# Depthwise convolution from four shifted copies on TensorE, tokens loaded first, modulation on ScalarE, and a shorter ring of split weights

## The chip, the cores and the metric

The kernel runs on one core of one Trainium2 chip. The metric is the device time of one execution in microseconds (us). Engines are named as in the profile: PE is TensorE (PEld its weight loads), DVE is VectorE, ACT is ScalarE, POOL is GpSimd, SP is SyncE, which here only starts DMAs.

## The reference

Two layers of a diffusion backbone, for 256 latent tokens (x) and 256 context tokens (xc) of width 1024, all in float32. Each sub-layer is modulated by vectors that come from `silu(c) @ w_mod` (adaLN).

```python
for l in range(2):
    sh1x, sc1x, g1x, sh2x, sc2x, g2x = split(silu(c) @ w_mod[l] + b_mod[l], 6)   # c_ctx likewise
    h_x = rmsnorm(x, norm1_g[l]) * (1 + sc1x) + sh1x                             # h_c likewise
    u = h @ w_in[l]                    # 1024 -> rec 512, gate 512, values 512, gates 512
    r = dwconv(u_rec, conv_w, conv_b)  # 4 taps; then RG-LRU scans forward and backward
    lru = scans(r) * gelu(u_gate)
    g = u_values * sigmoid(u_gates)
    g = dwconv(g, dw_w, dw_b)          # depthwise, 31 taps, 512 channels, padding 15
    conf = silu(layernorm(g, ln_g, ln_b))
    x = x + g1x * (concat(lru, conf) @ w_out[l])
    # second half: dense SwiGLU (1024 -> 2816 -> 1024) for l = 0, top 2 of 8 experts for l = 1
return rmsnorm(x, final_g)
```

In layer 0 both streams go through everything, 512 columns; in layer 1 only the latent 256 columns need all but the recurrence.

## The kernel before

Activations stand transposed, channels on partitions and the 512 tokens along the free axis. All weights pass through as **units** of 1 MB (128 x 2048 words, eight blocks of 256 output columns), in an order that is written out in the list `UNITS`: eight adaLN units of layer 0, `("ad", 0, 0..7)`, held in the eight buffers `first_mod`; then for i = 0..7 `("win", 0, i)` and two more adaLN units; four `wout`; the dense FFN as pairs `f1`, `f3` in groups of 4, 4 and 3, each group followed by four `f2`, with an adaLN unit of layer 1, `("ad", 1, q)`, after every second unit at first and after each unit from the seventeenth on; then eight `win` and four `wout` of layer 1, and last the router and the experts, which have a loop of their own (lines from L1267 and L1636 in the profile).

A unit passes through four engines. SP loads it into `raw` (a ring of 3 buffers). For a split unit ACT copies it rounded into `w_hi` (`hi(u)`, L607), DVE subtracts to get `w_lo` (`lo(u)`, L929), and PE does three products (high times high, low times high, high times low), 48 matmuls of 512 columns (`chunk`, L1401). Both rings `w_hi` and `w_lo` have 3 buffers (`RING = 3`). For an adaLN unit of layer 0 there is no split: PE multiplies it by `silu(c)` in four 128x32 tiles (L1503). For one of layer 1, `lo(u)` is `mod_sums`: DVE sums it up in eight steps (L910, L913) and PE only adds over partitions (L1494).

Every engine has one program, a loop over `UNITS` in which it does its part of unit u. The work on a unit two places ahead is the first thing in an iteration:

```python
for u, (kind, a, i) in enumerate(UNITS):
    if u + 2 < NU:
        lo(u + 2)          # DVE, L1133; ACT has hi(u + 2) in the same place, L750
```

Behind it stand the engine's duties for unit u: for `f3` DVE multiplies the two halves of SwiGLU (`g_prod`, L1193), which ACT rounds (`g_hi`, L607) and POOL subtracts (`g_lo`, L583); for `f2` and `wout` DVE adds to the residual `x_t` (L1124, L1126); for `win` there are the recurrence's four-tap convolution (L1051, L1054), its gates on ACT (L697) and decays (L705 to L717), the scan inputs (L1061, L1064) and scans.

The norms: ACT squares x, PE sums over partitions (L1391), ACT takes the root (L668), DVE the reciprocal (L989), then for each of the eight 128-channel blocks k DVE scales (L1006) and modulates (L1021, L1023) into `h`, ACT rounds it to `h_hi`, and POOL subtracts to `h_lo` (L533), which PE's first product waits for.

The 31-tap convolution acts on `glu_pad`, in four chunks of 128 channels, and is shared by three engines: in layer 0 chunks 0 to 2 and in layer 1 chunks 0 and 1 on DVE (L1038, one instruction a tap), of chunk 0 a half on POOL (L551 to L556), and the rest on PE, one 128x128 diagonal matrix a tap (L1427), which POOL writes (`tap_diags`, L565, four buffers).

At the start ACT's queue loads the tokens and the table of positions `pos_t` (1 MB), SP's queue the eight `first_mod` units and then the parameter rows (L446) ahead of the first `win` units. PE transposes tokens (L1359) between the first four adaLN units, ACT squares between the next four.

Of the kernel before, what the change touches and what calls it, by code (L numbers as in the profile page):

```python
# [5 lines left out]
F32 = mybir.dt.float32  # L6
# [110 lines left out]
RING = 3  # L117
# [3 lines left out]
def dit_kernel(nc, x, c, ctx, c_ctx, w_mod, b_mod, norm1_g, norm2_g, w_in, w_out,  # L121
# [18 lines left out]
    K, _, _ = sb("shape_consts", [P, K_W])  # L140
# [9 lines left out]
    zeros, _, _ = sb("zeros", [P, UC], F32R)  # L150
# [11 lines left out]
    assert DIAGS * P + C <= 2 * T  # L162
# [3 lines left out]
    diag, _, _ = sb("tap_diags", [P, DIAGS, P], at=h32_at)  # L166
# [8 lines left out]
    glu, _, _ = sb("glu_pad", [P, KL, 2, GW])  # L175
# [5 lines left out]
    pv, _, _ = sb("pool_product", [P, C], at=h32_at + DIAGS * P * 4)  # L181
# [12 lines left out]
    first_at = [hH_at + i * UW * 4 for i in range(4)] + [e_ + i * UW * 4 for i in range(3)] + [wl2_at]  # L194
# [9 lines left out]
    for s in range(RING, NW):  # L204
# [38 lines left out]

    xs = nc.dram_tensor("x_by_slot", [(ITEMS + 1) * CAP, D], F32)
# [6 lines left out]
    B_GATE = (5, B_ST)  # L251

# [13 lines left out]
    e_full = [nc.alloc_semaphore(f"e_full{s}") for s in range(NR)]  # L266
    gathered = [nc.alloc_semaphore(f"gathered{t}") for t in range(2)]
# [12 lines left out]
    def tap(l, t, c_):  # L280
        return par[:, 2 * l + 1, t * KL + c_:t * KL + c_ + 1]
# [53 lines left out]

    def by_dve(unit):
# [44 lines left out]
    LN_STEPS = 2 * KL + 1  # L381
    DECAY_ALL = 3 * DEPTH
# [38 lines left out]
    ROW_PARTS = [(0, R_END), (2, R_END), (1, TAPS * KL), (3, TAPS * KL)]  # L421
# [3 lines left out]
    with block:  # L425
# [179 lines left out]
        def _(act):  # L605
# [1126 lines left out]
```

## Time and profile before

| quantity | value |
|---|---|
| median of 3 runs | 1843.8 us (1841.29 to 1844.97) |
| the profiled execution | 1841.9 us, of which 1840.0 us are the span of the trace |
| start to the first product of `win` 0 | 63.07 us |
| products of `win` 0, then the rest of layer 0's mixer | 63 to 328 us |
| dense FFN with 16 of the adaLN units | 356 to 728 us |
| layer 1: norm, mixer, output projection | 728 to 920 us |
| router and experts | 920 to 1840 us, DMA at 364 GB/s |

Times are from the start of the trace's span. The busy time of PE is modelled from pipelined matmuls, so what counts is its gaps: a stretch in which PE is busy for all of its length is bound by PE. PEclk is the clock that PE was granted, 1.00 being 2.4 GHz and 0.50 being 1.2 GHz. In a row of the timeline, "[4.81 <-PE bank L1401]" means that the engine stood idle for 4.81 us before the instruction and that a matmul of line 1401 released it.

### The profile page before, as it was taken

How to read it: one execution, taken by the hardware profiler on the slowest of the kernel's cores; microseconds unless marked ns; L12 is line 12 of the kernel's file. 1: busy time of each engine (PE TensorE's matmuls, PEld its weight loads, DVE VectorE, ACT ScalarE, POOL GpSimd, SP SyncE). 2: the span in 40 equal slices, each digit the busy share in tenths (PEclk: the TensorE clock that was granted, in tenths of full speed). 3: DMA queues.
4: the chain of work that ended last, by engine and by line, in shares of the span. 5: the costliest groups of instructions: out<-in, count | busy, mean ns of one | idle time of the engine just before them, and what ended most of it. 6: DMA issues, size and time to landing. Idle time of an engine off the chain costs nothing.

```text
span 1840.0 us, 21606 instructions
## 1 busy us (share of the span) xinstructions
PE 1654.1 (90%) x7803; PEld 1327.2 (72%) x7803; DVE 1354.2 (74%) x1409; ACT 991.2 (54%) x875; POOL 251.8 (14%) x317
## 2 busy tenths in 40 slices
PE   3777978799999999787759999999999999999993
PEld 2455546588788886655758888888888888888882
DVE  1688964755546666678349888888888889898985
ACT  0413743222122123358237777878787878787873
POOL 1292231210010010565220000000000000000000
PEclk8889988899999999789869999999999999999997
DMA  9344452463445555120069999999999999999995
GB/s 317 118 138 137 137 160 69 130 213 126 149 138 177 189 172 161 57 73 20 0 263 371 375 386 365 396 370 400 362 398 360 406 355 402 357 408 349 406 364 192
DMA packets 194836, 458.47 MB, mean 249 GB/s; under 512 B 9184, under 2 KB 101344, under 8 KB 194784
## 3 DMA queue, kind: packets, MB, share of 16 engines
q1 hardware_dynamic: 191456, 449.37, 66.9%
q0 software_dynamic: 1664, 5.24, 0.8%
q10 hardware_dynamic: 1664, 3.16, 0.6%
q8 instruction: 33, 0.54, 0.1%
q14 instruction: 19, 0.16, 0.0%
HBM read 441.49 MB, written 16.25 MB: 249 GB/s over the span
## 4 chain that ended last, share of the span: by engine, by line
issue 49%; PE 33%; DVE 8%; POOL 4%; ACT 3%; DMA 2%; ACTq 0%; POOLq 0%; DVEq 0%
PE bank L1401 26%; PE bank L1427 2%; DVE conv_out L1038 2%; DMA pos_t<-in_pos_t 2%; PE bank L1391 2%; DVE h L1023 1%; POOL tap_diags L565 1%; POOL pool_product L554 1%; POOL conv_out L556 1%; PE bank L1414 1%; DVE w_lo L929 1%; DVE rstd L989 1%; PE bank L1494 1%; DVE rec_conv L1054 1%; PE bank L1503 1%
## 5 line engine op out<-in xcount | busy, mean ns | idle before, releaser
L607 ACT ACTIVATE w_hi<-raw 128x2048 fp32r<-128x2048 f32 (+1 forms) x375 | 680.7, 1829 | 290.3 <-PE bank L1636 92.5
L1267 DVE TENSOR_TENSOR w_lo<-raw,w_hi 128x2048 fp32r<-128x2048 f32 (+1 forms) x317 | 678.9, 2168 | 98.8 <-ACT w_hi L607 98.7
L1401 PE MATMUL bank<-h_hi,w_hi 128*128 128x512 f32 (+1 forms) x736 | 293.1, 398 | 79.0 <-POOL h_lo L533 42.5
L1401 PE MATMUL bank<-h_hi,w_lo 128*128 128x512 f32 (+1 forms) x736 | 280.4, 381 | 0.0
L1401 PE MATMUL bank<-h_lo,w_hi 128*128 128x512 f32 (+1 forms) x736 | 279.7, 380 | 0.0
L1636 PE MATMUL bank<-w_hi,xe_hi 128*128 128x512 f32 x864 | 255.1, 377 | 1.5 <-DVE xe_lo L1299 1.5
L1636 PE MATMUL bank<-w_hi,xe_lo 128*128 128x512 f32 x864 | 252.6, 374 | 0.0
L1636 PE MATMUL bank<-w_lo,xe_hi 128*128 128x512 f32 x864 | 251.9, 373 | 0.0
L1401 PEld LDWEIGHTS bank<-h_hi,w_hi 128*128 128x128 f32 x736 | 146.8, 199 | 116.1 <-issue 40.1
L929 DVE TENSOR_TENSOR w_lo<-raw,w_hi 128x2048 fp32r<-128x2048 f32 (+1 forms) x58 | 132.0, 2283 | 64.8 <-ACT w_hi L607 64.8
L1636 PEld LDWEIGHTS bank<-w_hi,xe_lo 128*128 128x128 f32 x864 | 152.5, 188 | 29.1
L1636 PEld LDWEIGHTS bank<-w_lo,xe_hi 128*128 128x128 f32 x864 | 152.4, 188 | 29.3
L1636 PEld LDWEIGHTS bank<-w_hi,xe_hi 128*128 128x128 f32 x864 | 152.0, 189 | 29.3 <-issue 1.9
L1401 PEld LDWEIGHTS bank<-h_lo,w_hi 128*128 128x128 f32 x736 | 147.2, 200 | 27.9 <-issue 3.6
L1401 PEld LDWEIGHTS bank<-h_hi,w_lo 128*128 128x128 f32 x736 | 146.3, 199 | 25.2
L1653 PE MATMUL bank<-w_hi,e_g_hi 128*128 128x512 f32 x396 | 125.3, 398 | 0.0
L1653 PE MATMUL bank<-w_lo,e_g_hi 128*128 128x512 f32 x396 | 122.5, 390 | 0.0
L1653 PE MATMUL bank<-w_hi,e_g_lo 128*128 128x512 f32 x396 | 122.3, 390 | 0.0
L600 POOL DMA_INDIRECT y_gathered<-y_by_slot,dest x4 | 3.8, 960 | 860.4 <-DMA y_by_slot<-y_rows 859.4
L913 DVE SCALAR_TENSOR_TENSOR mod_sums<-raw,silu_c,mod_sums 128x256 f32<-128x256 f32 x224 | 104.4, 506 | 4.0
L1038 DVE SCALAR_TENSOR_TENSOR conv_out<-glu_pad,params_t,conv_out 128x256 f32<-128x256 f32 (+2 forms) x150 | 97.0, 647 | 4.8
L1653 PEld LDWEIGHTS bank<-w_hi,e_g_lo 128*128 128x128 f32 x396 | 74.3, 188 | 16.1
(205 smaller groups left out, 1813.9 us busy)
## 6 DMA issues: line engine op xcount, KB each, us to landing
raw<-in_moe_w SPq DMA_DIRECT2D x250, 1024.0 KB, 7.4
raw<-in_moe_w SPq DMA_DIRECT2D x72, 768.0 KB, 5.4
raw<-in_w_mod SPq DMA_DIRECT2D x40, 1024.0 KB, 6.0
raw<-in_ffn_w SPq DMA_DIRECT2D x30, 1024.0 KB, 5.4
raw<-in_w_in SPq DMA_DIRECT2D x16, 1024.0 KB, 5.6
first_mod<-in_w_mod SPq DMA_DIRECT2D x8, 1024.0 KB, 23.7
raw<-in_w_out SPq DMA_DIRECT2D x8, 1024.0 KB, 5.1
x_by_slot<-zeros SPq DMA_DIRECT2D x12, 512.0 KB, 7.2
```

The lines of the kernel that those rows point to most:

```text
L554: inc(nc.gpsimd.tensor_tensor(v_, g_, tap(l, t, c_).to_broadcast([P, C if l == 0 else C // 2]), ALU.mult), "pool_conv")
L556: inc(nc.gpsimd.tensor_tensor(o_, o_, v_, ALU.add), "pool_conv")
L607: return nc.scalar.activation(dst, src, ACT.Copy, scale=scale)
L913: ins = V.scalar_tensor_tensor(o_, w_, s_, o_, ALU.mult, ALU.add)
L929: inc(V.tensor_tensor(wl[s][:, 0:n], raw_of(u)[:, 0:n], wh[s][:, 0:n].bitcast(F32), ALU.subtract), "lo_done")
L1038: inc(V.scalar_tensor_tensor(o_, g_, tap(l, t, c_), o_, ALU.mult, ALU.add), "conv_step")
L1267: inc(V.tensor_tensor(wl[s][:, 0:n], raw[i % NR][:, 0:n], wh[s][:, 0:n].bitcast(F32), ALU.subtract), "e_lo")
L1391: inc(mm(bank[b_][:, 0:n], w, sq[:, st["sq"] % 2, 0:n], start=(k == 0), stop=(k == count - 1)), "sum_mm")
L1401: last = mm(dst, l_[:, w_], r_[:, k, sel], start=(n == 0), stop=(n == 3 * k_n - 1))
L1427: inc(mm(dst, diag[:, m_ % DIAGS, :], src, start=(t == 0), stop=(t == TAPS - 1)), "pe_conv")
L1636: last = mm(bank[banks[h]][:, 0:n_], l_[:, k, :], r_[:, z * w_ + h * 512:z * w_ + h * 512 + n_], start=(k == 0 and n == 0), stop=(k == KD ...
L1653: last = mm(bank[B_Y[h]][:, :], l_[:, c % 2, b, :], r_[:, z * D + h * 512:z * D + h * 512 + 512], start=(i == E_AT["w2", 0, 0] and z == 0 ...
```

## The change

- **Convolution.** Neither DVE nor POOL convolves. DVE writes `glu_pad` for two chunks at a time, POOL's queue sends them to `glu_rows` in DRAM and reads each back four times, shifted by 0 to 3 columns, into `glu_by_taps`: for each group of 32 channels four copies stand in four blocks of 32 partitions. One matmul with a 128x32 stationary tile then does four taps of 32 channels, four groups fill the 128 output partitions, and eight such quads make 32 taps (one is zero). DVE builds all the stationary tiles of a chunk in one instruction of 1024 columns (`tap_diags`) and adds the bias at the end (`conv_out`). The order of the chunks is in `CONV_AFTER`.
- **Start.** SP's queue loads tokens and a smaller `pos_t` (the half that repeats is loaded once, 64 columns) ahead of the `first_mod` units; the parameter rows move to POOL's queue. PE transposes all tokens and sums the squares before the adaLN units.
- **Norm.** ACT modulates (`scale` and `bias` of one activation, two for a block, L638 of the new kernel) and rounds; DVE subtracts (`low`), POOL does nothing there.
- **Split weights.** `w_hi` and `w_lo` have 2 buffers (`RING_W = 2`), which makes room for the copies. `hi(u + 2)` and `lo(u + 2)` move from the start of the iteration to its end.

```diff
-POOL_CHUNK, DVE_CHUNKS, PE_CHUNKS = 0, ((0, 1, 2), (0, 1)), ((3,), (2, 3))
-DIAGS = 4
-DVE_ITEMS = (5, 10)
-PE_TAPS = (3, 8)
-PE_FROM = (5, 4)
+QUADS, GROUPS, GC = 8, 4, 32
+CONV_AFTER = ({2: 0, 3: 1, 5: 2, 6: 3}, {3: 0, 4: 1, 6: 2, 7: 3})
...
-RING = 3
+RING, RING_W = 3, 2
...
+            for t in range(2):
+                inc(sp.dma_start(xrow[:, t, :], ctx[0, t * P:(t + 1) * P, :]), "x_in", 16)
+                inc(sp.dma_start(xrow[:, 2 + t, :], tokens_in[0, t * P:(t + 1) * P, :]), "x_in", 16)
+            pos_rows = pos_t.rearrange("(k p) n -> p k n", p=P)
+            inc(sp.dma_start(pos[:, 0:KD // 2, :], pos_rows[:, 0:KD // 2, :]), "pos_in", 16)
+            inc(sp.dma_start(pos[:, KD // 2:KD, 0:GRID], pos_rows[:, KD // 2:KD, 0:GRID]), "pos_in", 16)
...
+            def shift_copies(l, pair):
+
+                some = slice(0, 2) if l == 0 else slice(1, 2)
+                n0 = 0 if l == 0 else GW
+                for h in range(2):
+                    c_ = 2 * pair + h
+                    pool.wait_ge(sem["glu_done"], KL * l + c_ + 1)
+                    pool.wait_ge(sem["pad_zero"], 4 * (l + 1))
+                    inc(pool.dma_start(gs[l, c_, :, n0:2 * GW].rearrange("p (s n) -> p s n", n=GW), glu[:, h, some, :]), "glu_out", 16)
+                pool.wait_ge(sem["glu_out"], 32 * (2 * l + pair + 1))
+                for h in range(2):
+                    c_ = 2 * pair + h
+                    if 2 * l + pair >= 1:
+                        pool.wait_ge(sem["pe_conv"], KL * l + c_ - 1)
+                    for j in range(GROUPS):
+                        src = gs[l, c_, :, :].rearrange("(g c) n -> c g n", c=GC)[:, :, n0 + j:2 * GW]
+                        pool.dma_start(g4[GC * j:GC * j + GC, h, :, n0:2 * GW - j], src).then_inc(taps_in[h], 16)
...
-                before = SPLIT.index(u) - RING
-                if before >= -1:
-                    act.wait_ge(sem["mm_done"], USED[SPLIT[before]] if before >= 0 else MM[("ad", 0, KD - 1)])
+                before = SPLIT.index(u) - RING_W
+                if before >= 0:
+                    act.wait_ge(sem["mm_done"], USED[SPLIT[before]])
...
+            def modulate(l, which):
+
+                sh = 0 if which == 1 else 3 * KD
+                act.wait_ge(sem["amp_done"], AMP[(l, which)])
+                for k in range(KD):
+                    m_ = cnt["h32"]
+                    act.wait_ge(sem["scaled"], cnt["scaled"] + 1)
+                    if m_ >= 2:
+                        act.wait_ge(sem["hL_done"], m_ - 1)
+                    for v_, half in ((1, slice(0, C)), (0, slice(C, T))):
+                        ins = nc.scalar.activation(h32[:, m_ % 2, half], norm_t[:, (0, 1, 3)[k % 3], half], ACT.Identity,
+                                                   scale=amp[:, k, v_:v_ + 1], bias=mt[l][:, sh + k, v_:v_ + 1])
+                        inc(ins, "h32_done" if v_ == 0 else "ctx_done")
+                    cnt["scaled"] += 1
+                    round_h(hH[:, k, :], slice(0, T))
...
-            hi(0)
-            hi(1)
             for u, (kind, a, i) in enumerate(UNITS):
-                if u + 2 < NU:
-                    hi(u + 2)
-                if kind == "ad" and a == 0 and KD // 2 <= i < KD:
-                    x_squares(0, 1, 0, range(2 * i - KD, 2 * i - KD + 2))
+                if u == 0:
+                    norm_root(0, 1, 0)
...
+                if u + 2 < NU:
+                    hi(u + 2)
...
+            def low(dst, n_sel):
+
+                m_ = state["low"]
+                dve.wait_ge(sem["hH_done"], m_ + 1)
+                hi_ = hH[:, dst, n_sel].bitcast(F32)
+                inc(V.tensor_tensor(hL[:, dst, n_sel], h32[:, m_ % 2, n_sel], hi_, ALU.subtract), "hL_done")
+                state["low"] += 1
...
+            def tap_diags(l, c_):
+
+                if KL * l + c_ >= 2:
+                    dve.wait_ge(sem["pe_conv"], KL * l + c_ - 1)
+                shape = [P, QUADS, GROUPS, GC]
+                inc(V.tensor_tensor(td[:, c_ % 2, :, :, :], mask32[:, :].unsqueeze(1).unsqueeze(1).to_broadcast(shape),
+                                    taps_of(l, c_).unsqueeze(3).to_broadcast(shape), ALU.mult), "td_done")
...
             for u, (kind, a, i) in enumerate(UNITS):
-                if u + 2 < NU:
-                    lo(u + 2)
...
+                if u + 2 < NU:
+                    lo(u + 2)
...
+            def conv(l, c_):
+
+                m_ = KL * l + c_
+                pe.wait_ge(sem["td_done"], m_ + 1)
+                pe.wait_ge(taps_in[c_ % 2], 64 * (m_ // 2 + 1))
+                if m_:
+                    pe.wait_ge(sem["pe_conv_out"], m_)
+                for q in range(QUADS):
+                    for g in range(GROUPS):
+                        dst = bank[B_CONV][GC * g:GC * g + GC, 0:T if l == 0 else C]
+                        if l == 0:
+                            dst = dst.rearrange("p (s n) -> p s n", s=2)
+                            src = g4[:, c_ % 2, g, :].rearrange("p (s n) -> p s n", s=2)[:, :, 4 * q:4 * q + C]
+                        else:
+                            src = g4[:, c_ % 2, g, GW + 4 * q:GW + 4 * q + C]
+                        last = mm(dst, td[:, c_ % 2, q, g, :], src, start=(q == 0), stop=(q == QUADS - 1))
+                inc(last, "pe_conv")
```

Order on DVE in the FFN, at the fourth pair of the second group, then the first `f2` units; line 1193 is `g_prod`, 910 and 913 the sums of an adaLN unit, 929 `w_lo`, 1124 and 1126 the residual. The kernel before:

```order
L929 TENSOR_TENSOR w_lo_70<-raw_62,w_hi_67 128x2048
L1193 TENSOR_TENSOR g_prod<-silu_out,bank 128x512 x2
L910 TENSOR_SCALAR mod_sums<-raw_63,silu_c 128x256
L913 SCALAR_TENSOR_TENSOR mod_sums<-raw_63,silu_c,mod_sums 128x256 x7
L929 TENSOR_TENSOR w_lo_68<-raw_64,w_hi_65 128x2048
L1124 SCALAR_TENSOR_TENSOR x_t<-bank,mod_t_52,x_t 128x256
L1126 SCALAR_TENSOR_TENSOR x_t<-bank,mod_t_52,x_t 128x256
L1124 SCALAR_TENSOR_TENSOR x_t<-bank,mod_t_52,x_t 128x256
L1126 SCALAR_TENSOR_TENSOR x_t<-bank,mod_t_52,x_t 128x256
L910 TENSOR_SCALAR mod_sums<-raw_62,silu_c 128x256
L913 SCALAR_TENSOR_TENSOR mod_sums<-raw_62,silu_c,mod_sums 128x256 x7
L929 TENSOR_TENSOR w_lo_69<-raw_63,w_hi_66 128x2048
```

The same place in the changed kernel, where 1186 is `g_prod`, 888 and 891 the sums, 907 `w_lo`, 1117 and 1119 the residual:

```order
L907 TENSOR_TENSOR w_lo_69<-raw_64,w_hi_67 128x2048
L888 TENSOR_SCALAR mod_sums<-raw_65,silu_c 128x256
L891 SCALAR_TENSOR_TENSOR mod_sums<-raw_65,silu_c,mod_sums 128x256 x7
L1186 TENSOR_TENSOR g_prod<-silu_out,bank 128x512 x2
L907 TENSOR_TENSOR w_lo_68<-raw_63,w_hi_66 128x2048
L888 TENSOR_SCALAR mod_sums<-raw_64,silu_c 128x256
L891 SCALAR_TENSOR_TENSOR mod_sums<-raw_64,silu_c,mod_sums 128x256 x7
L1117 SCALAR_TENSOR_TENSOR x_t<-bank,mod_t_52,x_t 128x256
L1119 SCALAR_TENSOR_TENSOR x_t<-bank,mod_t_52,x_t 128x256
L1117 SCALAR_TENSOR_TENSOR x_t<-bank,mod_t_52,x_t 128x256
L1119 SCALAR_TENSOR_TENSOR x_t<-bank,mod_t_52,x_t 128x256
L907 TENSOR_TENSOR w_lo_69<-raw_65,w_hi_67 128x2048
```

The `w_lo` that stood ahead of `g_prod` and of the residual rows stands behind them now.

Order on ACT at the third of the recurrence's four groups in layer 0, where 607 is a rounding copy, 697 a sigmoid, and 705 to 717 the decays and the root. The kernel before:

```order
L697 ACTIVATE rec_gate<-bank,params_t 128x512 x2
L791 ACT_TABLE_LOAD
L791 ACTIVATE gelu_gate<-bank 128x512
L607 ACTIVATE w_hi_66<-raw_62 128x2048
L697 ACT_TABLE_LOAD
L697 ACTIVATE in_gate<-bank,params_t 128x512 x2
L705 ACT_TABLE_LOAD
L705 ACTIVATE decay_a<-rec_gate,decay_rate 128x512 x2
L709 ACTIVATE rec_gate<-rec_gate,decay_rate 128x512 x2
L714 ACTIVATE root<-decay_a 128x512 x2
L717 ACT_TABLE_LOAD
L717 ACTIVATE root<-root 128x512 x2
```

The same place in the changed kernel (570 is the rounding copy, 668 the sigmoid, 676 to 688 the decays and the root):

```order
L668 ACTIVATE rec_gate<-bank,params_t 128x512 x2
L761 ACT_TABLE_LOAD
L761 ACTIVATE gelu_gate<-bank 128x512
L668 ACT_TABLE_LOAD
L668 ACTIVATE in_gate<-bank,params_t 128x512 x2
L676 ACT_TABLE_LOAD
L676 ACTIVATE decay_a<-rec_gate,decay_rate 128x512 x2
L680 ACTIVATE rec_gate<-rec_gate,decay_rate 128x512 x2
L685 ACTIVATE root<-decay_a 128x512 x2
L688 ACT_TABLE_LOAD
L688 ACTIVATE root<-root 128x512 x2
L570 ACTIVATE w_hi_67<-raw_63 128x2048
```

`w_hi` stood between the two sigmoid stages and now stands behind the whole chain of decays and root.

## Rows read from the trace of the kernel before

**Rows 1.** The page: busy us, share of the span and instructions of each engine.

```profile
PE 1654.1 (90%) x7803; PEld 1327.2 (72%) x7803; DVE 1354.2 (74%) x1409; ACT 991.2 (54%) x875; POOL 251.8 (14%) x317
```

**Rows 2.** Windows: length, busy of PE, PEld, DVE, ACT, POOL, PEclk, DMA share, GB/s.

```profile
0.00:63.00 63.00, 26.98 (x189) 14.30 (x189) 16.82 (x34) 11.85 (x19) 8.99 (x17) 0.88 0.80 267
63.00:79.00 16.00, 14.49 (x48) 10.65 (x48) 12.14 (x22) 6.09 (x9) 9.14 (x7) 0.82 0.01 2
79.00:244.00 165.00, 136.62 (x692) 89.67 (x690) 142.13 (x201) 75.99 (x93) 73.18 (x91) 0.95 0.42 143
356.00:728.00 372.00, 369.97 (x1670) 304.01 (x1670) 214.83 (x344) 88.40 (x82) 28.55 (x22) 1.00 0.52 170
743.00:759.00 16.00, 12.76 (x50) 10.99 (x51) 11.86 (x21) 6.03 (x10) 9.10 (x7) 0.50 0.00 1
759.00:882.00 123.00, 101.89 (x494) 77.29 (x492) 89.16 (x130) 70.96 (x84) 74.32 (x123) 0.93 0.16 52
920.00:1840.00 920.00, 872.25 (x4192) 731.80 (x4191) 777.69 (x535) 673.88 (x499) 14.74 (x16) 0.97 0.96 364
```

**Rows 3.** Waits, 79 to 244 us: total, times, longest.

```profile
PE bank L1401 <- DVE w_lo L929: 28.0, 5, 10.5
```

**Rows 4.** Waits, 759 to 905 us.

```profile
PE bank L1414 <- DVE rec_conv L1054: 9.2, 2, 8.2
```

**Rows 5.** Waits, 0 to 63 us.

```profile
DVE x_t L938 <- DMA pos_t<-in_pos_t: 28.2, 1, 28.2
```

**Rows 6.** DMA issues, 0 to 60 us: KB each, median us to landing.

```profile
first_mod<-in_w_mod SPq DMA_DIRECT2D x8, 1024.0 KB, 23.7
```

**Rows 7.** Timeline at the start: start us, us, engine, instruction, [idle before].

```profile
48.14 1.07 PE L1503 MATMUL bank<-first_mod,silu_c_cols 128*32 128x256 f32 x16
55.56 3.35 DVE L989 RECIPROCAL rstd<-rstd 128x512 f32<-128x512 f32 x1
63.07 0.77 PE L1401 MATMUL bank<-h_hi,w_hi 128*128 128x512 f32 x1 [8.31 <-POOL h_lo L533]
```

**Rows 8.** Timeline of the norm ahead of layer 1's mixer.

```profile
741.37 1.30 POOL L533 TENSOR_TENSOR h_lo<-h,h_hi 128x512 fp32r<-128x512 f32 x1 [48.04 <-ACT h_hi L607]
741.15 0.41 DVE L1021 TENSOR_SCALAR h<-norm_tmp,norm_scale,mod_t 128x256 f32<-128x256 f32 x1
741.47 1.35 DVE L1023 TENSOR_SCALAR h<-norm_tmp,norm_scale,mod_t 128x256 f32<-128x256 f32 x1
```

**Rows 9.** Groups of instructions, 79 to 244 us: busy, mean ns, idle before.

```profile
L1427 PE MATMUL bank<-glu_pad,tap_diags 128*128 128x512 f32 x54 | 25.4, 605 | 0.0
L1038 DVE SCALAR_TENSOR_TENSOR conv_out<-glu_pad,params_t,conv_out 128x512 f32<-128x512 f32 x58 | 44.0, 759 | 1.8
```

**Rows 10.** Timeline of ACT at a decay chain.

```profile
141.94 1.28 ACT L705 ACT_TABLE_LOAD   x1
149.79 0.37 ACT L607 ACTIVATE mod_rows<-bank 128x256 f32<-128x256 f32 x1
```

**Rows 11.** Timeline of the FFN, from an `f3` past an adaLN unit.

```profile
551.98 0.69 DVE L1193 TENSOR_TENSOR g_prod<-silu_out,bank 128x512 f32<-128x512 f32 x1 [4.81 <-PE bank L1401]
552.15 0.48 PE L1401 MATMUL bank<-h_hi,w_hi 128*128 128x512 f32 x1
552.70 0.63 ACT L607 ACTIVATE g_hi<-g_prod 128x512 fp32r<-128x512 f32 x1 [4.87 <-DVE g_prod L1193]
553.24 1.90 ACT L607 ACTIVATE w_hi<-raw 128x2048 fp32r<-128x2048 f32 x1
557.52 2.28 DVE L929 TENSOR_TENSOR w_lo<-raw,w_hi 128x2048 fp32r<-128x2048 f32 x1
```

**Rows 12.** Timeline of the FFN, from an `f2` past an adaLN unit.

```profile
597.81 0.48 DVE L1124 SCALAR_TENSOR_TENSOR x_t<-bank,mod_t,x_t 128x256 f32<-128x256 f32 x1 [3.20 <-PE bank L1401]
597.97 0.48 PE L1401 MATMUL bank<-g_hi,w_hi 128*128 128x512 f32 x1
```

**Rows 13.** Timeline of PE at layer 1's LayerNorm sums.

```profile
886.58 2.93 PE L1452 MATMUL bank<-conv_out,shape_consts 128*128 128x256 f32 x6 [4.74 <-DVE conv_out L1038]
```

More of the change, by code:

```diff
@@ L153, in dit_kernel @@
     wh0_at = place["at"]
-    wh = [sb(f"w_hi{s}", [P, UW], F32R)[0] for s in range(RING)]
-    wl = [sb(f"w_lo{s}", [P, UW], F32R)[0] for s in range(RING)]
+    wh = [sb(f"w_hi{s}", [P, UW], F32R)[0] for s in range(RING_W)]
+    wl = [sb(f"w_lo{s}", [P, UW], F32R)[0] for s in range(RING_W)]
     scratch = place["at"]
-    wl2_at = scratch - UW * 4
     gate_r, nb_at, _ = sb("decay_a", [P, 2, T])
@@ L203, in dit_kernel @@
         raw.append(t)
-    for s in range(RING, NW):
+    for s in range(RING_W, NW):
         t, _, e_ = sb(f"w_hi{s}", [P, UW], F32R, at=e_)
@@ L334, in lru_at, with convs, conv_outs @@
         return found
+    def convs(u):
+        return [(l, c_) for l in range(DEPTH) for i, c_ in CONV_AFTER[l].items() if AT[("win", l, i)] == u]
+    def conv_outs(u):
+        return [(l, c_) for l in range(DEPTH) for i, c_ in CONV_AFTER[l].items()
+                if min(AT[("win", l, i)] + (2, 1)[l], AT[("wout", l, 0)]) == u]
     def by_dve(unit):
@@ L569, in _ @@
             for l in range(DEPTH):
-                full = side(l, "x")
-                conv(l)
-                diagonals(l)
+                for pair in range(2):
+                    shift_copies(l, pair)
                 if l == 0:
@@ L575, in _ @@
                     load_block_diag(1)
-                for k in range(KD):
-                    low(hL[:, k, cols(full)], hH[:, k, cols(full)], cols(full))
-                if l == 0:
-                    norm_low(0)
                     for j in range(2 * sum(FFN_GROUPS)):
@@ L885, in _ @@
             V = nc.vector
-            state = dict(step=0, h32=0, mod=0, norm=0, scaled=0)
+            state = dict(step=0, h32=0, mod=0, low=0)
             def step(ins):
@@ new lines, in low, with norm @@
+            def low(dst, n_sel):
[4 more added lines that the diff above has]
+                state["low"] += 1
+            def norm(l, which):
+                def scaled(k):
+                    two = norm_t[:, (0, 1, 3)[k % 3], :].rearrange("p (s n) -> p s n", s=2)
+                    inc(V.tensor_tensor(two, xT[:, :, k, :], rstd[:, :].rearrange("p (s n) -> p s n", s=2), ALU.mult), "scaled")
+                if (l, which) == (0, 1):
+                    inverse_root(l, which, 0)
+                    scaled(0)
+                    scaled(1)
+                    amplitudes(l, which)
+                else:
+                    amplitudes(l, which)
+                    inverse_root(l, which, 0)
+                    scaled(0)
+                    scaled(1)
+                for k in range(KD):
+                    if k + 2 < KD:
+                        scaled(k + 2)
+                    low(k, slice(0, T))
+                state["h32"] += KD
@@ new lines, in last_norm @@
+            def last_norm():
+                amplitudes(1, 2)
+                inverse_root(1, 2, 1)
+                dve.wait_ge(sem["amp_done"], AMP[(1, 2)])
+                for k in range(KD):
+                    t_ = norm_t[:, (0, 1, 3)[k % 3], 0:C]
+                    if k >= 3:
+                        dve.wait_ge(sem["fT_done"], k - 2)
+                    inc(V.tensor_tensor(t_, xT[:, 1, k, :], rstd[:, 0:C], ALU.mult), "scaled")
+                    dve.wait_ge(sem["scaled"], 3 * KD + k + 1)
+                    inc(V.tensor_scalar(fT[:, k, :], t_, amp[:, k, 0:1], mt[1][:, 3 * KD + k, 0:1], ALU.mult, ALU.add), "fT_done")
@@ L1118, in mix @@
                     inc(V.tensor_tensor(sel(c_), sel(c_), two(rstd[:, 0:w]), ALU.mult), "ln_step")
+                for c_ in range(KL):
+                    low(KL + c_, n)
                 state["h32"] += KL
@@ L1466, in mix @@
                 pe.wait_ge(sem["hL_done"], HL[("mix", l)])
+            tokens(range(KD))
+            sums(T, KD, ones)
             for u, (kind, a, i) in enumerate(UNITS):
```

313 lines of the change are left out of this document (107 added, 206 removed).

## The prediction

> **What bounds the kernel now.** I began with the page's engine line [rows 1]: PE is busy for 1654 of 1840 us, the other engines for less. The share says little by itself, so I read stretch by stretch [rows 2]. From 920 us the experts run at a DMA share of 0.96 and 364 GB/s; the change touches nothing there, so I take 0 for it. From 356 to 728 us the FFN has PE busy for 369.97 of 372 us at full clock: whatever delays PE there is paid in full. In the mixer of layer 0 (79 to 244 us) PE is busy for 136.6 of 165 us and DVE for 142.1; PE's one large wait is 28.0 us in five pieces, for `w_lo` on DVE [rows 3]. Layer 1 (759 to 882 us) has 101.9 of 123 us, with 9.2 us in wait for the recurrence's convolution on DVE [rows 4]. At the start the path is tokens (28.2 us for the table of positions [rows 5]), squares, norm, with the first product at 63.07 us [rows 7]. So the freed DVE and POOL time counts in the start and the mixers, and the new order counts in the FFN.
>
> **Start: -8 us.** The path becomes the last `first_mod` unit, then amplitudes, modulation. Before, the eight units land in a median of 23.7 us from issue [rows 6], and behind them the parameter rows hold SP's queue. With the tokens (2 MB) and some 0.6 MB of positions ahead, and 8 MB of units behind them at 400 GB/s or so (an estimate; the mean over the first 63 us is 267 [rows 2]), the last unit lands near 38 us and `win` 0 near 43 us. Then come `w_hi` 1.90 and `w_lo` 2.28 [rows 11], which stands ahead of the reciprocal on DVE, the reciprocal 3.35 [rows 7], two scalings 1.3, amplitudes 0.65, and ACT's modulation and rounding with DVE's low part, together 2.1: 43 + 4.2 + 3.35 + 4.05 is 54.6, say 55, against 63.07. Bounds: 51 to 58, by `win` 0 landing at 40.5 to 46.
>
> **First products: -2 us.** Before, `h_lo` takes 1.30 us on POOL and while it runs the modulation on DVE takes 1.35 instead of 0.41 us [rows 8]. That makes 2.2 us a block; on ACT a block would take two activations and a rounding, 1.4 (an estimate from 0.63 us for 512 columns [rows 11]). In layer 0 PE is busy for 14.5 of the 16 us anyway, at clock 0.82 [rows 2], so only 2 come back. The Trainium skill, "GPSIMD Engine Reference", specifications, says that GpSimd shares its SBUF interfaces with VectorE and that they contend for certain DVE instructions. The trace agrees, 0.41 against 1.35 us; by that rule too the loss goes when POOL falls silent.
>
> **Mixer of layer 0: +5 us, the least certain term.** PE's 31 taps for one chunk cost 25.4 us for the 54 records in this stretch [rows 9]. An fp32 matmul leaves two records, so that is 0.94 us a tap. Afterwards each of four chunks takes 8 quads. If the four 128x32 tiles of a quad run side by side, a quad costs what one tap does: 32 x 0.94 = 30 us, +5 at the most. That they do: in the adaLN product 16 records, eight fp32 matmuls of 256 columns, take 1.07 us [rows 7], so 0.27 us for one of 512 columns and 1.07 for four; by this price 32 quads are 34 us, +9; I take +5. Of 28.0 us of waits, what becomes? The DVE convolution was ahead of `w_lo` (0.759 us x 58 [rows 9]) and goes. But `w_hi` now stands behind ACT's chain of decays, 7.85 us from its table load to its end [rows 10], and `w_lo` behind the scan inputs, the recurrence and the four-tap convolution, and all of these behind the matmuls of unit u itself. Walking each engine's order with durations of this trace, I get waits of 4.9 (`win` 1), 7 (`win` 2, where the decay rates of layer 1 stand ahead of `w_lo`), 4.3, 2.4, 3.2 and 5.1 us for `win` 4 to 7: 27 us, against 28. So no gain from waits, -1, and with one more unsure us for the loads of copies +5 in all. Bounds: -20 (if most of the new waits hide) to +20.
>
> **Mix and norm after it: -5 us.** Eight low parts of 1.30 us on POOL become DVE instructions of about 0.68 us: 8 x 0.62 = 5. The norm ahead of the FFN gains as much, and loses it, since eight sums of an adaLN unit, for `("ad", 1, 0)`, stand ahead of its reciprocal: 0.
>
> **FFN: +47 us, plus 2 for the clock.** Where an `f3` is followed by an adaLN unit, PE goes straight on to the unit behind, whose weights are now split only after the `f3` is done. Before, PE starts at 552.15, 0.17 us after `g_prod` began [rows 11]. Now `g_prod` 0.69, `g_hi` (from 552.70 to 553.24), `w_hi` 1.90 and `w_lo` 2.28 stand in line: 551.98 + 0.72 + 0.54 + 1.90 + 2.28 is 557.42, with 0.08 for the semaphore 557.50, so 5.35 us of empty PE. In the order that happens after pairs 3 and 4 of the second group and after all three of the third, the last with a shorter unit (4.5): 4 x 5.35 + 4.5 = 25.9. Where an `f2` is followed by an adaLN unit, the two residual instructions of 0.48 [rows 12] and `w_lo` are in line: 597.81 + 0.48 x 2 + 0.08 + 2.28 = 601.13 against 597.97, 3.2 us. There are four such places, two of 2.8, one of 2.7 and one of 0.9: 22.0, less 0.85 of a gap that is there already. Sum 47. The cover that hid this, the split two units ahead, is exactly what has gone. Two neighbouring split units without an adaLN unit between them keep 11.3 us of PE time as cover, against 4.2 for the split, and cost nothing. What a gap does to the clock the rows show only at the far end: after 8 us of idle PE, at 743 us, it was granted 0.50, that is 1.2 GHz [rows 2]. Gaps of 3 to 5 us may cost nothing or about 1 us each; I add 2, bounds 0 to 8. Low bound of the term: if DVE's residual and `w_lo` went faster than before, 40; if my places are counted wrongly by a third, 32.
>
> **Layer 1: -17 us.** Its norm before: 16 us for 12.76 us of PE at clock 0.50 [rows 2], first low part late by POOL. The 3.2 idle us go, the chain ahead is 2 to 3 us shorter, and a denser PE is granted its clock sooner, 2: -8. Its mixer: the wait of 4.74 us for the convolution's end ahead of the LayerNorm [rows 13] goes, of the 9.2 us [rows 4] perhaps half comes back, since DVE has less to do: -9, bounds -18 and 0.
>
> **Switching tile shapes.** PE now goes between 128x128 and 128x32 tiles eight times for the convolution. The row [rows 7] has 16 such records in 1.07 us between two other products, without a pause that I could price; so I put 0. The Trainium skill, "TensorEngine Tiling (Array Packing)", section on tiling modes, speaks against the change here: changing the mode drains TensorE. By rows, a drain of one tap's length (0.94 us) on entering and one on leaving, for each of eight chunks, would be 15 us; that is a rival below.
>
> **Sum.** -8 - 2 + 5 - 5 + 0 + 47 + 2 - 8 - 9 = +22, +0.5 for the tail of layer 1 and +0.5 for POOL's slower issue of DMAs: +23. From the profiled execution, 1841.9, that is 1865; that execution is 1.9 us under the median of the runs, 1843.8.
>
> **Rivals.**
> *The freed engines win (faster).* The 28.0 us of waits in layer 0 vanish (-20 in place of +5) and the FFN's gaps are only the `w_lo` part, because ACT and DVE have the rest done early: 47 falls to 24. Then 1841.9 - 8 - 2 - 20 - 5 + 24 - 17 = 1814 at the best, and about 1835 if only one of the two holds. It decides once the gaps of the FFN stay under about 24 us with the mixer as I walked it. For it: DVE loses 44.0 us on one chunk pair alone [rows 9]. Against it: PE is at 369.97 of 372 in the FFN, and `w_lo` there waits for `g_prod`, which waits for PE. Chance 0.12.
> *The tiles don't run side by side.* 32 matmuls a chunk at 0.94 are 30 us instead of 7.5, over eight chunks (half as long in layer 1) +135: 1998. The adaLN row speaks against it. Chance 0.04.
> *Copies come late.* A chunk goes to DRAM and back by POOL's queue; if each of four pairs waits 4 us more than walked, +16: 1881. Chance 0.12.
> *The clock falls in the gaps.* Ten gaps at 1 us, and more in the mixers: +8 to 12, 1875. Chance 0.12.
> *A pause at each change of tile shape* (1.9 us for each of eight chunks, if the change of shape costs two taps' length): +15, 1880. Chance 0.05.
> *No change within 0.2%* (3.7 us, about what a measurement here can tell): 0.05. *My sum*: 0.50.
>
> **The numbers.** 1865. The bounds of the mixers (-25 and +20) and of the start make 1846 to 1880, which holds my sum and most of the late copies and the clock. Its own range is 1855 to 1875. Faster 0.13, same 0.06, slower 0.81.
>
> **What the new profile would show.** PE in the FFN has some thirteen gaps that add up to 45 to 50 us, released by `w_lo`, of 5.3 us after an `f3` and about 3 after an `f2`; nothing between units that follow each other. The first product starts at 55 us. A quad takes 0.9 to 1.1 us. Waits for `w_lo` in layer 0's mixer still add up to 20 to 30 us. The prediction is wrong if those gaps are missing or if the mixer of layer 0 is over 20 us shorter.

## The result: 2.8% slower, 1894 against 1843 us

The changed kernel takes 1894.13 us in the median of 4 runs (1892.67 to 1897.21), the kernel before 1843.14 (1841.29 to 1844.97). The ratio is 1.0279, with a 95% interval of 1.0261 to 1.0297. The forecast of 1865 us had the sign, and not the size: the time lies outside the range of 1846 to 1880. The profiled execution has a span of 1895.4 us, 55.4 more than before.

The engine line of the changed kernel's page answers to [rows 1]:

```profile
PE 1667.2 (88%) x8191; PEld 1332.8 (70%) x8191; DVE 1244.7 (66%) x1262; ACT 1015.8 (54%) x923; POOL 88.2 (5%) x126
```

DVE lost 110 us of work and POOL 164, PE gained 13, and the span still grew. The windows show where; they answer to those of [rows 2] (length, busy of PE, PEld, DVE, ACT, POOL, PEclk, DMA share, GB/s), shifted to the same places in the program:

```profile
0.00:54.00 54.00, 24.77 (x252) 14.68 (x252) 15.93 (x35) 14.30 (x23) 19.70 (x40) 0.90 0.89 304
54.00:69.00 15.00, 14.84 (x80) 10.59 (x80) 7.76 (x16) 14.18 (x25) 0.00 (x0) 0.91 0.00 1
69.00:236.00 167.00, 141.79 (x818) 91.98 (x819) 64.87 (x113) 62.70 (x75) 11.04 (x20) 0.90 0.56 168
356.00:797.00 441.00, 394.00 (x1659) 320.99 (x1658) 215.53 (x343) 87.43 (x83) 28.63 (x22) 0.93 0.46 144
828.00:938.00 110.00, 83.89 (x594) 59.89 (x592) 61.12 (x76) 68.77 (x82) 11.04 (x20) 0.87 0.33 94
975.00:1895.00 920.00, 874.35 (x4188) 732.43 (x4186) 778.26 (x535) 673.73 (x498) 12.87 (x16) 0.97 0.96 364
```

The FFN is the row from 356 us on. It lasts 441 us where it lasted 372 [rows 2]: PE is idle for 47 us of it instead of 2, and busy for 394 instead of 370 with the same matmuls. The second difference, 24 us, is the clock, 0.93 instead of 1.00. Between fixed points of PE's program, before and after:

| from, to | before | after | difference | forecast |
|---|---|---|---|---|
| start, first product of layer 0 | 63.07 | 53.88 | -9.2 | -8 |
| to the first output projection | 201.2 | 211.2 | +10.0 | +3 |
| to the first product of the FFN | 75.5 | 75.1 | -0.4 | -5 |
| to the first product of layer 1 | 403.1 | 471.3 | +68.2 | about +47 |
| to the second part of layer 1's output projection | 160.1 | 145.3 | -14.8 | about -15 |
| to the end | 937.1 | 938.7 | +1.6 | +1 |

The timeline of the changed kernel behind the fourth pair of the second group shows one of the large gaps; PEld rows are left out, and it answers to [rows 11]:

```profile
558.92 0.50 PE L1493 MATMUL bank<-shape_consts,mod_sums 128*128 128x1 f32 x4
559.12 0.69 DVE L1186 TENSOR_TENSOR g_prod<-silu_out,bank 128x512 f32<-128x512 f32 x1 [4.81 <-PE bank L1398]
559.85 0.63 ACT L570 ACTIVATE g_hi<-g_prod 128x512 fp32r<-128x512 f32 x1 [4.86 <-DVE g_prod L1186]
560.38 3.69 ACT L570 ACTIVATE w_hi<-raw 128x2048 fp32r<-128x2048 f32 x2
...
562.31 2.29 DVE L907 TENSOR_TENSOR w_lo<-raw,w_hi 128x2048 fp32r<-128x2048 f32 x1 [2.50 <-ACT w_hi L570]
...
564.65 0.79 PE L1398 MATMUL bank<-h_hi,w_hi 128*128 128x512 f32 x1 [5.23 <-DVE w_lo L907]
...
565.25 0.63 PE L1398 MATMUL bank<-h_lo,w_hi 128*128 128x512 f32 x1
565.67 0.63 PE L1398 MATMUL bank<-h_hi,w_lo 128*128 128x512 f32 x1
```

The four instructions stand in line as forecast, 5.23 us of empty PE against 5.35. But read the last rows too: the next matmul starts 0.43 us after the one ahead, where at full clock it is 0.23. PE came back from the gap at half clock. A window on just that stretch, and one behind it:

```profile
564.60:572.00 7.40, 7.35 (x23) 5.86 (x24) 6.53 (x11) 0.00 (x0) 0.00 (x0) 0.72 0.76 235
572.00:589.00 17.00, 17.00 (x77) 14.00 (x76) 3.76 (x8) 1.83 (x3) 1.29 (x1) 1.00 0.44 146
```

At 0.72 for 7.4 us, 2.1 us are lost; then the clock is 1.00 again until the next gap. The gap behind an `f2`, which answers to [rows 12]:

```profile
611.87 0.50 PE L1398 MATMUL bank<-g_hi,w_hi 128*128 128x512 f32 x1 [3.17 <-DVE w_lo L907]
```

Here the clock falls a little later: five matmuls start 0.23 us apart, and from 613.13 us on eight start 0.43 us apart. There are thirteen such gaps, at the thirteen places that the prediction had counted in the order; the shortest, 0.70 us, has no slow matmuls behind it.

In layer 0's mixer the waits for `w_lo` answer to [rows 3], and the convolution of a chunk is a single row. First the waits from 69 to 236 us, then PE's timeline at the first chunk:

```profile
PE bank L1398 <- DVE w_lo L907: 25.4, 6, 6.9
```

```profile
109.53 7.08 PE L1428 MATMUL bank<-glu_by_taps,tap_diags 128*32 128x512 f32 x64
116.42 1.91 PE L1502 MATMUL bank<-raw,silu_c_cols 128*32 128x256 f32 x32
```

PE's whole convolution in layer 0, before (one chunk of four, 31 taps) and after (all four):

```profile
L1427 PE MATMUL bank<-glu_pad,tap_diags 128*128 128x512 f32 x62 | 31.7, 651 | 0.0
L1428 PE MATMUL bank<-glu_by_taps,tap_diags 128*32 128x512 f32 x256 | 28.3, 594 | 0.0
```

In layer 1, before (two chunks) and after (four):

```profile
L1427 PE MATMUL bank<-glu_pad,tap_diags 128*128 128x256 f32 x124 | 32.4, 401 | 5.4 <-POOL tap_diags L565 4.5
L1428 PE MATMUL bank<-glu_by_taps,tap_diags 128*32 128x256 f32 x256 | 14.8, 384 | 0.0
```

At the end of layer 0's mixer PE waits for the rows of an adaLN unit, and in layer 1 for the last chunk of the convolution. First the two waits of the kernel before, then those of the changed kernel:

```profile
PE bank L1382 <- ACT mod_rows L607: 2.8, 1, 2.8
PE bank L1452 <- DVE conv_out L1038: 4.7, 1, 4.7
```

```profile
PE bank L1379 <- ACT mod_rows L570: 9.6, 1, 9.6
PE bank L1448 <- DVE conv_out L1035: 9.6, 1, 9.6
```

### The profile page after: what moved, and what is told of

It is laid out like the page before. It is cut to its first block, busy times and chain, and to the rows that moved or that the text cites. A ratio compares the mean times of both kernels' runs of the same rounds, so it can differ in the third digit from the quotient of the medians.

```text
span 1895.4 us, 22062 instructions
## 1 busy us (share of the span) xinstructions
PE 1667.2 (88%) x8191; PEld 1332.8 (70%) x8191; DVE 1244.7 (66%) x1262; ACT 1015.8 (54%) x923; POOL 88.2 (5%) x126
## 4 chain that ended last, share of the span: by engine, by line
issue 47%; PE 7%; ACT 3%; DVE 3%; POOL 0%; DMA 0%; POOLq 0%; ACTq 0%; DVEq 0%
PE bank L1398 5%; PE bank L1388 0%; ACT h L638 0%; DVE rec_conv L1051 0%; DVE w_lo L907 0%; PE bank L1411 0%; PE bank L1428 0%; POOL x_by_slot L558 0%; PE bank L1568 0%; ACT w_hi L570 0%; DMA y_gathered<-y_by_slot,dest 0%; ACT L668 0%; DVE rstd L963 0%; ACT L761 0%; ACT decay_a L676 0%
## 5 line engine op out<-in xcount | busy, mean ns | idle before, releaser
L1398 PE MATMUL bank<-h_hi,w_hi 128*128 128x512 f32 (+1 forms) x736 | 297.5, 404 | 96.1 <-DVE w_lo L907 45.7
L1398 PE MATMUL bank<-h_hi,w_lo 128*128 128x512 f32 (+1 forms) x736 | 285.1, 387 | 0.0
L1398 PE MATMUL bank<-h_lo,w_hi 128*128 128x512 f32 (+1 forms) x736 | 284.8, 387 | 0.0
L1398 PE MATMUL bank<-g_hi,w_hi 128*128 128x512 f32 x176 | 77.0, 438 | 27.2 <-DVE w_lo L907 27.2
L1186 DVE TENSOR_TENSOR g_prod<-silu_out,bank 128x512 f32<-128x512 f32 x22 | 15.1, 688 | 109.9 <-PE bank L1398 109.9
```

The costliest lines, as they stand in the source:

```text
L1186: inc(V.tensor_tensor(gt[:, j % 2, :], sg[:, j % 4, :], bank[2 + h][:, :], ALU.mult), "g_prod")
L1398: last = mm(dst, l_[:, w_], r_[:, k, sel], start=(n == 0), stop=(n == 3 * k_n - 1))
```

## Experiments

All ran in rounds beside the kernel before, whose median in these rounds was 1843.6, 1842.6 and 1842.9 us.

**1. The early split back in the FFN alone.**

```diff
+    def ahead(u):
+        return u + 2 < NU and UNITS[u + 2][0] != "ad" and UNITS[u + 1][0] == "ad" and UNITS[u][0] in ("f3", "f2")
...
+                if ahead(u):
+                    hi(u + 2)
...
-                if u + 2 < NU:
+                if u + 2 < NU and not ahead(u):
                     hi(u + 2)
```

These are the lines of ACT's loop; DVE's loop has `lo(u + 2)` in the same two places.

> The changed kernel, with one thing altered: in the FFN, where a unit f3 or f2 is followed by an adaLN unit, the split (w_hi on ACT, w_lo on DVE) of the unit behind it stands at the start of the iteration again, not at its end. Ring of 2 kept. Theory A (the order alone makes the FFN slow, and each gap of PE costs its own length and then about 2 us of lowered clock): the twelve gaps, 45 us, and the lowered clock behind them, 27 us, go; 1894 - 70 = about 1825, below the kernel before (1843), and PE granted 1.00 in the FFN. Rival B (the clock in the FFN is lower for another reason, so that only the gaps come back): about 1850. Rival C (with 2 buffers the early split waits for its buffer): no change, about 1890.

Measured: 1822.88 us (1822.20 to 1825.68), ratio 0.9893 (0.9876 to 0.9909), 71 us less than the changed kernel. Its FFN in a window:

```profile
356.00:728.00 372.00, 369.92 (x1664) 303.07 (x1662) 220.92 (x345) 88.01 (x84) 28.67 (x22) 1.00 0.54 171
```

That is the row of the kernel before, to a tenth of a microsecond, with two buffers in place of three. Theory A holds, and the shorter ring costs nothing in the FFN: what cost 70 us is the place of two calls.

**2. The gaps filled with work.**

```diff
                     inc(last, "mt_mm")
+                    fill = {"f3": 22, "f2": 11}.get(UNITS[u - 1][0], 0)
+                    for f_ in range(fill if u + 1 < NU and UNITS[u + 1][0] in ("f1", "f2") else 0):
+                        mm(bank[5][:, :], hH[:, f_ % KD, 0:P], hH[:, f_ % KD, :], start=True, stop=True)
```

> The changed kernel, with idle PE time in the FFN filled: after the sums of an adaLN unit that follows an f3, 22 extra matmuls of 512 columns into a bank that nothing reads, after an f2 11 of them. The waits for w_lo stay as they are; only PE is busy in them. Theory A (idleness lowers the granted clock, about 2 us lost behind each gap): the lowered clock goes, 1894 - 20 to 27 = 1868 to 1874. Rival B (the clock is lower for another reason, or matmuls after a wait for w_lo are slow by themselves): 1894 or a little more, since 22 x 0.23 = 5.0 us and 11 x 0.23 = 2.5 us just fit in the gaps.

Measured: 1873.14 us (1872.44 to 1877.20), ratio 1.0168 (1.0151 to 1.0185), 21 us less than the changed kernel, for doing more. The stretch of its FFN:

```profile
356.00:797.00 441.00, 427.32 (x1890) 345.46 (x1888) 229.28 (x362) 101.13 (x105) 28.71 (x22) 0.98 0.46 146
```

The clock is 0.98 where it was 0.93, and in the part ahead of layer 1's norm, with all the places that were filled, it is 1.00:

```profile
356.00:770.00 414.00, 410.57 (x1835) 334.53 (x1834) 212.85 (x341) 85.83 (x80) 28.71 (x22) 1.00 0.48 151
```

The order of the split was left as it is, so the 21 us are the price of PE's being idle, paid after the gap. This separates the two parts of the FFN's loss: 45 us of gaps and some 21 to 24 us of clock.

**3. The kernel before with the late split.** Three buffers, convolution on three engines, only the calls moved, on ACT as shown and on DVE likewise.

```diff
 for u, (kind, a, i) in enumerate(UNITS):
-    if u + 2 < NU:
-        hi(u + 2)
     ...
+    if u + 2 < NU:
+        hi(u + 2)
```

> The kernel before, with one thing altered: the split of the unit two ahead stands at the end of each iteration on ACT and on DVE, as in the changed kernel; three buffers, the convolution, the start and the norms stay. Theory A (the order is the cause): FFN longer by 65 to 70 us as in the changed kernel, and the mixers longer too since DVE still convolves there: 1843 + 70 to 100. Rival (the shorter ring is the cause): no more than 10 us slower.

Measured: 1948.51 us (1944.12 to 1950.17), ratio 1.0563 (1.0545 to 1.0581): 105 us slower than before, a little beyond what I expected. Its FFN, on a stretch 4 us longer than the one above:

```profile
391.00:836.00 445.00, 397.48 (x1677) 323.63 (x1677) 217.83 (x344) 96.16 (x89) 30.75 (x24) 0.93 0.45 143
```

The same loss, in a kernel that shares nothing else with the change: from the first product of the FFN to the first of layer 1 it takes 471.6 us, the changed kernel 471.3. The rest of the loss, 38 us in the profiled execution, falls in layer 0 between the first product and the FFN; the start is 0.9 us longer, and what follows the FFN is no longer at all. Most of the 38 us are waits for `w_lo`, 58.4 us here (60 to 391 us) against 28.0 before:

```profile
PE bank L1401 <- DVE w_lo L929: 58.4, 7, 14.7
```

With the same late split and no convolution on DVE the changed kernel waits only 25.4 us, which fits DVE's convolution being in the way; no run moves that alone. So the late split costs 105 us without the rest of the change, and the changed kernel is 54 us below that.

**4. The early split wherever an adaLN unit stands ahead of the split one.** In layer 0's input projection too, not only in the FFN; elsewhere the late split stays.

```diff
+        return u + 2 < NU and UNITS[u + 2][0] != "ad" and UNITS[u + 1][0] == "ad" and UNITS[u][0] != "ad" or u + 2 < NU and UNITS[u + 2][0] == "win" and UNITS[u + 2][2] and UNITS[u + 1][0] == "ad"
```

> As the early split in the FFN, and in the input projection of layer 0 too: there the split of the next win unit stands at the start of the first adaLN unit's iteration, ahead of the gate sigmoids and decays on ACT and of the scan inputs, recurrence and four-tap convolution on DVE, the place it had in the kernel before. Theory A: of the 25 us of waits for w_lo in layer 0's mixer and of 15 us of lowered clock behind them at least half goes: 15 to 35 us less than the run with the early split in the FFN alone. Rival B: what stood behind w_hi and w_lo (gates, recurrence) is late instead, and the mix waits for it: within 5 us of that run.

Measured: 1803.33 us (1802.43 to 1803.92), ratio 0.9783 (0.9766 to 0.9799): 19.5 us less than with the FFN alone, 2.2% faster than the kernel before. The waits and windows of its mixer (66 to 220 us, where the changed kernel took 167):

```profile
PE bank L1406 <- DVE w_lo L913: 9.4, 4, 2.9
```

```profile
66.00:220.00 154.00, 139.71 (x895) 89.39 (x893) 66.03 (x115) 70.77 (x87) 15.31 (x28) 0.98 0.61 186
```

The waits fell from 25.4 to 9.4 us and the clock rose from 0.90 to 0.98. Theory A holds: gates and recurrence, which now stand behind the split, did not make the mix later by as much. The waits at the end of the mixer stay about as they were, 9.55 us for the adaLN rows and 8.40 us ahead of the output projection (8.26 in the changed kernel).

**5. One quad of eight.** Leaves out 28 of 32 taps of each convolution.

```diff
-                for q in range(QUADS):
+                for q in range(1):
```

> The kernel with the early split everywhere (1803 us), with seven of the eight quads of every convolution left out on TensorE, so that only 4 of 32 taps are computed; the change of tile shape, the copies and the biases stay. It prices the convolution on PE and tells the change of shape apart. Theory A (a quad of four 128x32 tiles costs 0.88 us in layer 0, 64 records in 7.07 us, about half in layer 1, and the change of shape nothing): 7 x 4 x 0.88 = 24.8 us less PE work in layer 0 and about 12 in layer 1; where it is off PE's path waits for w_lo take its place, so 15 to 37 us faster, 1766 to 1788. Rival B (the change of shape, which stays in, is most of the price): under 10 us faster.

Measured: 1776.67 us (1774.26 to 1779.25), ratio 0.9641 (0.9625 to 0.9658), 27 us less than experiment 4. That is inside what the quads' own time allows (15 to 37 us). The change of tile shape stays in this run, so the time alone does not price it. Its trace does: one quad, and what PE did just ahead of it and starts just behind it:

```profile
119.92 1.88 PE L1419 MATMUL bank<-rec_conv,block_diag 128*128 128x512 f32 x4
121.73 1.06 PE L1436 MATMUL bank<-glu_by_taps,tap_diags 128*32 128x512 f32 x8
122.61 1.69 PE L1510 MATMUL bank<-raw,silu_c_cols 128*32 128x256 f32 x28
```

Eight quads take 7.08 us, so each of the other seven adds 0.86 us, and the one alone takes 1.06, of which 0.88 pass until the next product starts. The four 128x128 matmuls start 0.43 us apart, and the quad starts 1.81 us after the first of them, where four such steps are 1.72. That leaves about 0.1 us for the change of shape.

**6. Work ahead of the norms' first products.** `fill` adds 16, 14, 14, 10 and 10 fp32 matmuls of 256 columns.

```diff
+            def fill(n):
+                for _ in range(n):
+                    mm(bank[5][:, 0:2 * P], K[:, K_ID:K_ID + P], K[:, K_ID:K_ID + 2 * P], start=True, stop=True)
```

> The kernel with the early split everywhere (1803 us), with extra fp32 matmuls of 256 columns into a bank that nothing reads, ahead of the first products of the norms (16, 14, 14) and of the output projections (10 each), so that PE is busy for 5 to 8 of the 8 to 10 us in which it waits there. Nothing waits less. Theory A (idleness lowers the granted clock): the 2 to 3 us lost behind each of five gaps go in part, 5 to 12 us faster, 1791 to 1798. Rival B (the clock after these gaps is set otherwise, or the extra matmuls overrun the gaps): 1803 or more.

Measured: 1801.35 us (1800.50 to 1804.27), ratio 0.9779 (0.9762 to 0.9795). The clock over the whole span rose; the first line is experiment 4, the second this one:

```profile
core 0: 1800.6 us, clock 0.954
```

```profile
core 0: 1798.7 us, clock 0.962
```

2 us less in the median, and the intervals overlap with experiment 4: not told apart from nothing, and short of the 5 to 12 us that theory A gave. The work ahead of the output projection missed its aim, since in layer 0 a gap of 7.42 us without work still lay ahead of it, with PE at half clock behind:

```profile
242.69 0.76 PE L1406 MATMUL bank<-h_hi,w_hi 128*128 128x512 f32 x1 [7.42 <-issue]
243.25 0.63 PE L1406 MATMUL bank<-h_lo,w_hi 128*128 128x512 f32 x1
243.68 0.63 PE L1406 MATMUL bank<-h_hi,w_lo 128*128 128x512 f32 x1
```

**7. The adaLN sums ahead of the last residual instructions.**

```diff
-        return u + 2 < NU and UNITS[u + 2][0] != "ad" and ...
+        return u + 2 < NU and UNITS[u + 2] == ("ad", 1, 0) or u + 2 < NU and UNITS[u + 2][0] != "ad" and ...
```

> The kernel with the early split everywhere (1803 us), with one more piece put back early: the sums of the adaLN unit that follows the first f1, 6.2 us on DVE, stand ahead of the last residual instructions and not between them and the norm's reciprocal. Theory A (they hold up the norm ahead of the FFN): its trace had the reciprocal at 311.7 where the root would let it go at about 309.3, so 2 to 3 us faster, 1800 to 1801. Rival B (the root on ACT comes last anyway): no change.

Measured: 1800.84 us (1800.22 to 1805.27), ratio 0.9769 (0.9753 to 0.9786). The median is where theory A put it, but the intervals overlap with experiment 4, so the time does not tell it apart from no change. The trace does show the step: DVE's reciprocal is now released by ACT's root, and PE's wait ahead of the FFN's first product is 7.54 us where it was 10.08 in experiment 4:

```profile
313.58 3.35 DVE L969 RECIPROCAL rstd<-rstd 128x512 f32<-128x512 f32 x1 [2.35 <-ACT rstd L630]
```

```profile
320.37 0.77 PE L1406 MATMUL bank<-h_hi,w_hi 128*128 128x512 f32 x1 [7.54 <-DVE h_lo L986]
```

**8. The bias ahead of the last scans.**

```diff
                 if kind == "wout" and i == 0:
+                    for l, c_ in conv_outs(u):
+                        conv_out(l, c_)
                     for l, c_ in lru_at(u, 1 if a else 2):
...
-                for l_, c_ in conv_outs(AT[("wout", l, 0)]):
-                    conv_out(l_, c_)
```

> The kernel with the early split everywhere (1803 us), with DVE adding the bias of the last convolution chunk ahead of the last scans, not behind them, so that PE can sum for the LayerNorm while DVE scans. In layer 1 PE waits 9.9 us for this. Theory A: the sums leave the path, 2 to 5 us faster, 1798 to 1801. Rival B (the product of scan and gate, which stands behind the scans, holds the output projection as long): within 1 us.

Measured: 1805.31 us (1802.38 to 1806.75), ratio 0.9794 (0.9778 to 0.9811). That is 2 us above experiment 4 in the median, with intervals that overlap, so no gain: rival B. PE's timeline in layer 1 has the sums right behind the last convolution now, and the waits of experiment 4, 9.94 us ahead of the last sums and 2.23 behind them, have become one of 12.18 behind them:

```profile
837.71 1.99 PE L1456 MATMUL bank<-conv_out,shape_consts 128*128 128x256 f32 x8
851.88 0.55 PE L1406 MATMUL bank<-h_hi,w_hi 128*128 128x256 f32 x1 [12.18 <-issue]
```

**9. Experiments 6 (the three norms only) and 7 together.**

> The two additions that helped, put together on the kernel with the early split everywhere (1803 us): the adaLN sums ahead of the last residual instructions, and the extra matmuls ahead of the three norms' first products only. If the two are independent, the 2.5 us of the one and the 2 us of the other add up: 1799, with 1797 to 1801. If the extra matmuls now overrun the shorter gap ahead of the FFN, 1801 or more.

Measured over five rounds: 1802.37 us (1800.28 to 1805.35), ratio 0.9779 (0.9766 to 0.9793). The 1799 us of two gains added up did not come: the intervals of experiments 6, 7 and 9 all overlap with that of experiment 4, and none of them is shown to gain anything. The version to keep is that of experiment 4, which has the fewest lines.

## Why the prediction was wrong, step by step

- **"Plus 2 for the clock", "bounds 0 to 8"**: this is the term that failed. The FFN's clock costs 24 us by PE's busy time and 21 us by experiment 2; behind each of the twelve gaps over 2 us, 1.3 to 2.7 us are lost, behind gaps of 2.95 us as much as behind those of 5.23. I had put 0 to 1 us on a gap. The trace of the kernel before allowed a wider range: in layer 0's mixer waits of 2.95 us (at 84.07) and 3.80 us (at 145.71) were followed by no matmul at half clock, waits of 10.51 and 9.15 us by ten or eleven, some 2.4 us lost each. Thirteen gaps at 0 to 2.4 us are 0 to 31 us, not 0 to 8. With 24 in place of 2 the sum is 45 of the 55.4 us between the two profiled executions (51 by the medians); the other ten are in layer 0's mixer (+7.0 beyond the forecast) and behind it (+4.6), less 1.2 at the start. The rival with the clock named the mechanism and priced it, mixers included, at about a third.
- **FFN, +47**: right, mechanism and size. The thirteen waits for `w_lo` add up to 45.8 us, 5.23 where 5.35 was forecast, 2.95 to 3.17 where it was 3.2.
- **Start, -8**: measured -9.2, right in its steps: `w_lo` at 43.89 and the reciprocal at 46.10 stand as forecast, ahead of ACT's modulation.
- **First products and mixer of layer 0, +3**: measured +10.0, by parts of which the forecast had some with the wrong sign. The waits for `w_lo` were forecast at 27 us and are 25.4, in six pieces, each close to the one forecast. PE's convolution was forecast to cost 5 us more and costs 3.4 less, 28.3 against 31.7: the 25.4 us of [rows 9] hold 54 of the chunk's 62 records, and a quad costs 0.885 us and not a tap's 0.94. Two things were missing. One is the clock, 0.90 in this stretch against 0.95 [rows 2]: behind the six waits 8 to 14 matmuls start 0.43 us apart, 1.7 to 2.9 us lost each and 14 together, against 5 behind the waits of the kernel before. The other is the end of the mixer. ACT writes the rows of an adaLN unit behind its chain of decays, in both kernels; PE had the last taps of its convolution to do meanwhile and waited 2.80 us, and now has none and waits 9.55. The wait ahead of the output projection's first product grew too, from 6.52 to 8.26 us.
- **Mix and norm behind it, -5**: measured -0.4. The low parts did become cheaper, 0.69 us on DVE, but PE's wait inside the output projection only fell from 6.59 to 5.72 us, and the one ahead of the FFN's first product rose from 8.35 to 10.34. Experiment 7 shows 2.5 us of the latter to be the adaLN sums ahead of the reciprocal.
- **Layer 1, -17**: measured -14.8, close by luck in its larger half. To the first recurrence it is 6.5 us shorter (forecast -8, and for the reason given: PEclk is 0.79 where it was 0.50). Behind it, it is 8.3 us shorter (forecast -9), but not for the reason given: both waits that were to go or to halve grew, the one for the convolution's end from 4.7 to 9.6 us and those for `rec_conv` from 9.2 to 12.1. What paid is a term that the sum did not have, PE's own convolution, 14.8 us where it was 32.4, and its waits for POOL's diagonal matrices, 4.5 us, which are gone.
- **The rivals.** That the freed engines win is wrong for the changed kernel. It is right for the rest of the change: with the split early again (experiment 4), it is 2.2% faster than before. The copies are not late: PE's one wait for them in experiment 4 is 2.1 us. By the Trainium skill, "TensorEngine Tiling (Array Packing)", section on tiling modes, changing the mode drains TensorE; in this case's traces hardly anything of it can be seen: a convolution starts at 109.53 us, while the records of the products ahead of it still run (from 109.10 for 0.51 us), and by the starts in experiment 5's trace about 0.1 us is left for a change, where that rival had 1.9 us for each chunk.

## What to carry to other kernels

When work that prepares a stage is moved behind the engine's other duties in a loop, find each place where the stage between has no work for the bound engine: there the whole preparation lies bare. Price a new gap on TensorE by its length and then by the clock behind it, and take that price from gaps of similar length in the same kind of stretch, or keep it as a range as wide as those gaps show. An optimization that frees engines can be hidden by a change of order that came with it: measure the two apart before judging either.

## What the runs showed of the hardware

In the FFN of the changed kernel, a stretch at clock 1.00 but for its gaps, each of the twelve gaps of 2.51 to 5.23 us is followed by 6 to 13 matmuls at the level of 1.2 GHz (0.43 us apart instead of 0.23), 1.3 to 2.7 us lost, and not less behind a gap of 2.95 us than behind one of 5.23; the gaps of 0.70 and 1.19 us are followed by none, nor is one of 0.85 in the FFN of the kernel before. Keeping PE busy in the gaps with matmuls that nobody reads held the clock at 1.00 and gave 21 us back.

This does not carry over to every stretch. In the mixers, waits of 2.95 us (at 84 us) and 3.80 us (at 146 us) in the kernel before and one of 2.95 us in experiment 4 (at 71 us) were followed by no slow matmul, one of 1.91 us in the changed kernel (at 162 us) by eight in a row. What decides is open; no run here was made to tell them apart.

Four 128x32 tiles side by side take 0.885 us for 512 columns, by 64 records in 7.08 us, about what one 128x128 fp32 matmul of 512 columns takes (0.94 us, two records), and going over to them costs about 0.1 us.
